# Three seams of a two-block transformer kernel in which the last down chunk and the norm are done stream by stream

### What does this kernel compute?

```python
def rms_norm(x, gain):
    xf = x.astype(jnp.float32)
    return (xf * lax.rsqrt(jnp.mean(xf * xf, axis=-1, keepdims=True) + RMS_EPS) * gain).astype(x.dtype)

def modulate_2(x, gain, shift, scale):
    return rms_norm(x, gain) * (1 + scale) + shift

def swiglu_2(h, w_in, w_out):
    a, b = jnp.split(h @ w_in, 2, axis=-1)
    return (jax.nn.silu(a) * b) @ w_out

# in second_block, for layer i, and for the latent stream (c: the context stream) alike
x_lat = x_lat + 0.5 * mod_l[:, 2] * swiglu_2(modulate_2(x_lat, norm_gain[i, 0], mod_l[:, 0], mod_l[:, 1]),
                                         ffn_a_in[i], ffn_a_out[i])
h_l = modulate_2(x_lat, norm_gain[i, 1], mod_l[:, 3], mod_l[:, 4])
h_c = modulate_2(x_ctx, norm_gain[i, 1], mod_c[3], mod_c[4])
o_l, o_c = na_hyena_mixer(h_l, h_c, ...) if i % 2 == 0 else retention_mixer(h_l, h_c, ...)
```

### What does the change do?

The last of the eight down chunks at the three seams is done for the first 256 columns (the latent stream) first and then for the other 256, in different halves of a bank. In between, TensorE takes the sums and the spread of the first stream's norm at fixed places among the second stream's matmuls. VectorE adds the residual of the first stream, scales its eight chunks, and adds the residual of the second stream behind chunk 3. The second stream's inverse root is formed behind chunk 6 of the first. The following products begin with 256 columns; the second stream's chunks are scaled after the low part of the second weight block is made. In `l0_1` the first block's products of the second stream follow at once; in `l1_0` the second block's products of the first stream come between; in `l1_1` the first four blocks (the queries) use the first stream alone, and the scaling of the second stream is spread over the first three of them. In the last body of the three down products the unit of the fourth slot stands ahead of the low part of the third slot. In the mixer of `l0` ScalarE keeps a finished half of a query or key block before it rounds the next weights. In the mixer of `b1` the unit of place 7 moves to place 8, behind the evacuation of the first value row. Some semaphores are merged.

```diff
+LEAD = {"l0_1": "l0_down1", "l1_0": "l0_down2", "l1_1": "l1_down1"}
...
 
+            def lead_norm(name, shift, following):
+
+                r, base, k = NORMS[name]
+                n = BASE[following] + 1
+                act.wait_ge(sem["lead_dve"], lead_dve(name, "added"))
+                act.wait_ge(sem["square_used"], base + 6 + CREDIT)
+                act.activation(SQ[:, 1, 0:256], X[:, 7, 0:256], ACT.Square).then_inc(sem["lead_act"], 1)
+                act.wait_ge(sem["lead_pe"], lead_pe(name, "sums"))
+                act.activation(small[:, 16:18], px[1][:, 0, 0:2], ACT.Sqrt, bias=small[:, 0:1], scale=1.0 / D).then_inc(sem["lead_act"], 1)
+                for c in range(k):
+                    act.wait_ge(sem["lead_dve"], lead_dve(name, "scaled", c))
+                    act.activation(Yh8[:, c, 0:256], TMP[:, c % 2, 0:256], ACT.Identity, bias=shift(c, 0)).then_inc(sem["lead_act"], 1)
+                    if c == 3:
+                        act.wait_ge(sem["dve_evac"], EVAC[LEAD[name]][1] + 8)
+                        act.activation(SQ[:, 1, 256:512], X[:, 7, 256:512], ACT.Square).then_inc(sem["square_ready"], 1)
+                    if c == 5:
+                        act.wait_ge(sem["square_used"], base + k + CREDIT)
+                        act.activation(small[:, 18:20], px[1][:, 1, 0:2], ACT.Sqrt, bias=small[:, 0:1], scale=1.0 / D)\
+                            .then_inc(sem["rms_ready"], 1)
+                    if c >= 4:
+                        if c == 4:
+                            act.wait_ge(sem[f"raw{n % 2}_in"], (n // 2 + 1) * 16)
+                            act.wait_ge(sem["pe_block"], n - 2 + CREDIT + 1)
+                        part = slice(512 * (c - 4), 512 * (c - 3))
+                        ins = act.activation(whi[:, n % 2, part], raw[:, n % 2, part], ACT.Copy)
+                ins.then_inc(sem["hi_ready"], 1)
+
+            def rest_hi(name, shift, chunks):
+
+                for c in chunks:
+                    act.wait_ge(sem["scaled"], NORMS[name][1] + c + 1)
+                    act.activation(Yh8[:, c, 256:512], TMP[:, c % 2, 256:512], ACT.Identity, bias=shift(c, 1)).then_inc(sem["y_hi"], 1)
+
             def squares(name):
 
...
             for i in range(1, HALVES):
                 h = i // 2 - 3
-                if i % 2:
-                    next_hi(i // 2)
                 for k in ((0, 1) if i == 1 else (i,)):
                     if L0_IN[k // 2][0] in "qk":
                         keep_qk(k)
+                if i % 2:
+                    next_hi(i // 2)
                 if i in (2, 4, 8, 11):
                     qk_root((2, 4, 8, 11).index(i))
                 if i >= 6 and i % 2 == 0:
...
             act.preload_act_table(ACT.Exp)
             for b in range(len(L1_IN)):
                 hi_static(BASE["l1_in"] + b + 2, BLK)
+                if b < 3:
+                    rest_hi("l1_1", lambda c, s: mod(2, 3, c, s), (2 * b + 2, 2 * b + 3))
                 if b == 3:
                     act.wait_ge(sem["decay_dve"], 1)
...
+            def lead_pair(down):
+
+                name = next(m for m in LEAD if LEAD[m] == down)
+                n = BASE[down] + 14
+                pe.wait_ge(sem["dve_evac"], EVAC[down][1] + 6)
+
+                def part(half, kt, stream):
+                    w, cols = slice(P * kt, P * kt + P), slice(256 * stream, 256 * stream + 256)
+                    return three(pg[1][:, stream, cols], whi[:, half, w], wlo[:, half, w], Hh[:, 11 * half + kt, cols], Hl[:, 11 * half + kt, cols],
+                                 half == 0 and kt == 0, half == 1 and kt == 10)
+                pe.wait_ge(sem["lo_ready"], n + CREDIT + 1)
+                for stream in range(2):
+                    for kt in range(11):
+                        last = part(0, kt, stream)
+                last.then_inc(sem["pe_block"], 1)
+                pe.wait_ge(sem["lo_ready"], n + CREDIT + 2)
+                for kt in range(11):
+                    last = part(1, kt, 0)
+                last.then_inc(sem["lead_pe"], 1)
+                lead_total(name)
+                for kt in range(11):
+                    if kt == 2:
+                        lead_sums(name)
+                    if kt == 5:
+                        lead_turn(name)
+                    last = part(1, kt, 1)
+                last.then_inc(sem["pe_block"], 1)
...
+            def lead_sums(name):
+
+                pe.wait_ge(sem["lead_act"], lead_act(name, "square"))
+                for t in range(2):
+                    m = pe.matmul(px[1][:, 0, t:t + 1], SQ[:, 1, P * t:P * t + P], ones[:, 0:1], start=False, stop=(t == 1))
+                m.then_inc(sem["lead_pe"], 1)
+
+            def lead_turn(name):
+
+                pe.wait_ge(sem["lead_dve"], lead_dve(name, "inverse"))
+                for t in range(2):
+                    m = pe.matmul(px[0][:, 0, P * t:P * t + P], small[:, 20 + t:21 + t].broadcast_to([P, P]), ident[:, :], start=True, stop=True)
+                m.then_inc(sem["lead_pe"], 1)
...
+            def lead_products(name, u, n, signal):
+
+                def part(kt, half, cols):
+                    w = slice(256 * kt + P * half, 256 * kt + P * half + P)
+                    return three(pg[u][:, half, cols], whi[:, n % 2, w], wlo[:, n % 2, w], Yh8[:, kt, cols], Yl8[:, kt, cols], kt == 0, kt == 7)
+
+                for kt in range(8):
+                    pe.wait_ge(sem["lead_dve"], lead_dve(name, "lo", kt))
+                    part(kt, 0, slice(0, 256))
+                    last = part(kt, 1, slice(0, 256))
+                    if kt == 4:
+                        rest_sums(name)
+                    if kt == 6:
+                        rest_turn(name)
+                if signal:
+                    last.then_inc(sem["pe_block"], 1)
+                return part
+
+            def lead_blocks(name, phase):
+
+                n, ebase = BASE[phase], EVAC[phase][1]
+                first, second, base = slice(0, 256), slice(256, 512), NORMS[name][1]
+                pe.wait_ge(sem["dve_evac"], ebase - 1)
+                pe.wait_ge(sem["lo_ready"], n + CREDIT + 1)
+                part = lead_products(name, 0, n, False)
+                pe.wait_ge(sem["dve_evac"], ebase)
+                pe.wait_ge(sem["lo_ready"], n + CREDIT + 2)
+
+                def other(kt, half, cols):
+                    w = slice(256 * kt + P * half, 256 * kt + P * half + P)
+                    return three(pg[1][:, half, cols], whi[:, 1, w], wlo[:, 1, w], Yh8[:, kt, cols], Yl8[:, kt, cols], kt == 0, kt == 7)
+                for kt in range(8):
+                    for half in range(2):
+                        other(kt, half, first)
+                for kt in range(8):
+                    pe.wait_ge(sem["y_lo"], base + kt + 1)
+                    for half in range(2):
+                        last = part(kt, half, second)
+                last.then_inc(sem["pe_block"], 1)
+                for kt in range(8):
+                    for half in range(2):
+                        last = other(kt, half, second)
+                last.then_inc(sem["pe_block"], 1)
+
             def product(name, first=0):
                 mode, blocks, tokens = INFO[name]
...
+                            four(j)
+                        four(3, (0,))
+                        lead_pair(name)
                         return
...
             def first_halves():
 
+                pe.wait_ge(sem["dve_evac"], evacuated("l0_down1")[1])
                 pe.wait_ge(sem["lo_ready"], base + CREDIT + 1)
+                part = lead_products("l0_1", 0, base, False)
                 for kt in range(8):
                     pe.wait_ge(sem["y_lo"], y_before("l0_1") + kt + 1)
                     for half in range(2):
-                        w = slice(256 * kt + P * half, 256 * kt + P * half + P)
-                        last = three(pg[0][:, half, :], whi[:, base % 2, w], wlo[:, base % 2, w], Yh8[:, kt, :], Yl8[:, kt, :],
-                                     kt == 0, kt == 7)
+                        last = part(kt, half, slice(256, 512))
                         if kt == 7:
                             last.then_inc(sem["mix_half"], 1)
...
                 pe.wait_ge(sem["lo_ready"], n + CREDIT + 1)
+                if b == 0:
+                    lead_products("l1_1", u, n, True)
+                    return
+                if b == 4:
+                    pe.wait_ge(sem["y_lo"], y_before("l1_1") + 8)
                 if kind == "v":
...
                 pe.matmul(px[0][:, 0, 0:256], ones[:, :], VS[:, :], start=True, stop=True).then_inc(sem["ret_var"], 1)
 
+            pe.wait_ge(sem["dve_evac"], EVAC["l1_down1"][1] + 7)
             for b in range(len(L1_IN)):
+                if b == 1:
+                    pe.wait_ge(sem["dve_evac"], evacuated("l1_down1")[1])
                 l1_block(b)
                 if b == 1:
...
-                        if last and name in ADA_MORE:
```

(145 more changed lines are left out.)

25 lines of the change are left out of this document (14 added, 11 removed).

### What did one profiled run look like?

The page is one execution under the profiler, slowest core; times in us unless marked ns, Lnnn a source line. Parts: engine busy times, 40 slices in busy tenths (PEclk is TensorE's granted clock), DMA queues, the critical chain, the costliest instruction groups (busy, mean ns, idle before and its releaser), DMA issues.

```text
span 2535.6 us, 38668 instructions
## 1 busy us (share of the span) xinstructions
PE 2449.5 (97%) x14394; PEld 2144.9 (85%) x14394; DVE 1512.8 (60%) x2431; ACT 890.2 (35%) x1088; POOL 381.1 (15%) x353
## 2 busy tenths in 40 slices
PE   6998989999999998999999999999999999999999
PEld 5998879999888887867788888778888789999999
DVE  7666767977877664355487876642222365555444
ACT  4443454454222223432232222232222232244443
POOL 2110531211111102332201111001110001000110
PEclk9999989999999999999999999999999999999999
DMA  7777736854655544211235555422222331234455
GB/s 282 275 261 269 257 130 208 273 201 166 213 195 185 176 157 149 72 63 50 83 117 193 195 180 179 163 83 99 95 79 95 105 133 67 67 117 166 167 175 171
DMA packets 79871, 400.08 MB, mean 158 GB/s; under 512 B 8816, under 2 KB 12912, under 8 KB 54704
## 3 DMA queue, kind: packets, MB, share of 16 engines
q1 hardware_dynamic: 77216, 393.39, 45.0%
q0 software_dynamic: 1056, 3.67, 0.5%
q10 hardware_dynamic: 1520, 1.95, 0.2%
HBM read 396.88 MB, written 2.10 MB: 157 GB/s over the span
## 4 chain that ended last, share of the span: by engine, by line
PE 85%; DVE 7%; ACT 3%; DMA 3%; issue 2%; POOL 0%; ACTq 0%; SPq 0%; DVEq 0%; POOLq 0%
PE pg L1100 24%; PE pg L1102 24%; PE pg L1101 24%; PE pg L1159 2%; PE pg L1161 2%; PE pg L1160 2%; DMA raw<-w_d 2%; DVE wlo L1864 1%; PE px L1795 1%; DMA raw<-w_t 1%; DVE TMP L2026 1%; DVE Yl L2017 1%; ACT whi L645 1%; PE px L1558 1%; PE pg L1597 1%
## 5 line engine op out<-in xcount | busy, mean ns | idle before, releaser
L1100 PE MATMUL pg<-Yh,whi 128*128 128x256 f32 (+1 forms) x2808 | 951.5, 339 | 34.6 <-DVE Yl L2017 18.6
L1101 PE MATMUL pg<-Yl,whi 128*128 128x256 f32 (+1 forms) x2808 | 941.1, 335 | 0.0
L1102 PE MATMUL pg<-Yh,wlo 128*128 128x256 f32 (+1 forms) x2808 | 940.8, 335 | 0.0
L1869 DVE TENSOR_TENSOR wlo<-raw,whi 128x2048 fp32r<-128x2048 f32 (+1 forms) x202 | 415.0, 2054 | 520.0 <-ACT whi L650 519.4
L1100 PEld LDWEIGHTS pg<-Yh,whi 128*128 128x128 f32 x2808 | 539.3, 192 | 99.5 <-issue 26.9
L1102 PEld LDWEIGHTS pg<-Yh,wlo 128*128 128x128 f32 x2808 | 539.1, 192 | 52.6
L1101 PEld LDWEIGHTS pg<-Yl,whi 128*128 128x128 f32 x2808 | 539.7, 192 | 51.6
L650 ACT ACTIVATE whi<-raw 128x2048 fp32r<-128x2048 f32 (+1 forms) x202 | 348.4, 1725 | 569.5 <-PE pg L1102 537.0
L1100 PE MATMUL pg<-Hh,whi 128*128 128x256 f32 (+1 forms) x1056 | 356.1, 337 | 6.5 <-DVE wlo L1869 4.4
L1102 PE MATMUL pg<-Hh,wlo 128*128 128x256 f32 (+1 forms) x1056 | 354.4, 336 | 0.0
L1101 PE MATMUL pg<-Hl,whi 128*128 128x256 f32 (+1 forms) x1056 | 354.4, 336 | 0.0
(11 more groups left out here) (328 smaller groups left out, 2349.6 us busy)
## 6 DMA issues: line engine op xcount, KB each, us to landing
raw<-w_t SPq DMA_DIRECT2D x194, 1024.0 KB, 5.0
ada<-w_ada SPq DMA_DIRECT2D x200, 512.0 KB, 3.6
raw<-w_d SPq DMA_DIRECT2D x96, 704.0 KB, 4.1
ADA<-w_ada SPq DMA_DIRECT2D x16, 512.0 KB, 14.5
NB<-na_bias POOLq DMA_DIRECT2D x8, 256.0 KB, 3.0
X<-x_t ACTq DMA_DIRECT2D x2, 512.0 KB, 16.3
spectrum<-HF POOLq DMA_DIRECT2D x1, 1024.0 KB, 11.1
X<-ctx_t SPq DMA_DIRECT2D x1, 1024.0 KB, 7.4
```

What stands on the lines that cost most here:

```text
L1100: pe.matmul(out, w_hi, y_hi, start=first, stop=False)
L1101: pe.matmul(out, w_hi, y_lo, start=False, stop=False)
L1102: return pe.matmul(out, w_lo, y_hi, start=False, stop=last)
L1869: dve.tensor_tensor(wlo[:, n % 2, 0:size], raw[:, n % 2, 0:size], whi[:, n % 2, 0:size].bitcast(F32), ALU.subtract)\
```

### How fast was the old version?

| | |
|---|---|
| time, median of three runs | 2532.59 us (2531.02 to 2532.93) |
| profiled execution | 2537.28 us, span 2535.6 us |
| TensorE busy | 2449.5 us (97%) |
| VectorE busy | 1512.8 us (60%) |
| ScalarE busy | 890.2 us (35%) |
| GpSimd busy | 381.1 us (15%) |
| share of TensorE in the chain that ended last | 85% |
| share of VectorE, ScalarE and DMA in it | 7%, 3%, 3% |
| TensorE's mean granted clock | 0.985 |

### Faster or slower?

Change in run time: -0.35%.

| | before | after |
|---|---|---|
| time, median of twelve runs | 2531.23 us (2526.56 to 2533.57) | 2521.60 us (2517.63 to 2529.76) |
| ratio, 95% interval | 1 | 0.9965 (0.9953 to 0.9976) |
| profiled execution | 2537.28 us, span 2535.6 us | 2521.01 us, span 2518.8 us |

The kernel is 9.6 us faster by the medians, about half of the 19 us that the prediction's terms add up to.

A forecast was written before the change was run, and what follows sets the result against it. The prediction took TensorE as the bound, starving at three seams from a down product into the next norm. Its terms summed to 19 us, 17 kept for handovers and half-width passes, giving 2515.5 us, range 2507 to 2524.

The forecast's parts named there:

- the seam into the mixer of `l1`: Third seam: second block opens about 11 us after the down product instead of 21.6, 10 us won.
- the seam into the first feed-forward of `l1`: Second seam: stream 1 is scaled under the second block's products, about 4 us won.
- the order in the two mixers: Second mixer: evacuation ahead of weight rounding, about 2 of 3.0 us; first mixer: value row's wait, about 1 us.
- the seam into the mixer of `l0`: First seam: stream 1 has nothing else to hide behind, VectorE paces it, about 2 us won.
- The largest term: Third seam, into the mixer of `l1`: 10 us won.
- The opening chain of the first stream: At the seams: residual, square, sums, root and spread of stream 0 hide behind stream 1's 33 matmuls, worth 4 us.
- Half a chunk: Scaling one stream's chunk, with the low part and ScalarE's turn: about 1 us, eight at 8 to 9 us.
- the prediction's strongest case against itself: Half chunks cost nearly full ones in handovers, leftover scaling delays mixers' weights, seams grow: near 2540 us.
- The sum: Seams and mixers together: 19 us won, 17 kept for handovers and half-width passes.

### Why the prediction had the direction right and the gain nearly twice too large

**The main cause of the outcome.** The kernel fell from 2531.2 to 2521.6 us, ratio 0.9965. It gained at the seam into the mixer of `l1` (with that seam put back alone the ratio was 0.9986, 0.21% worse), at the seam into the first feed-forward of `l1` (put back alone 0.9981, 0.16% worse) and by the order in the two mixers (put back alone 0.9981, 0.16% worse). It lost at the seam into the mixer of `l0`: with that one put back alone the kernel took 2517.2 us, ratio 0.9944, 0.21% better. These add up to 0.32%, beside the 0.35% measured. Each has an uncertainty of about 0.17%, so the times alone hardly lift the parts out of the noise, and the traces have to carry them. With one part put back, the stretch around the first of these seams (from a low part on VectorE ahead of it to one behind it; a low part is the remainder `wlo` of a weight block) grew by 8.7 us and the one around the second by 3.5, and TensorE's two waits in the mixers by 3.6 together. At the seam that lost, take the time from the start of the down product's last low part to the end of the first mixer block: it was 37.2 to 38.2 us in four executions with the new seam, and 34.6 and 35.6 us in the two with the old one.

**The step that failed: the seam into the mixer of `l0` was booked with 2 us won, and it costs 2 to 5.** By the stretch from the low part through the whole mixer it costs 2.2 us, by the times 4.4 to 5.3. The prediction saw that the second stream has nothing to hide behind there, and took VectorE's work as the pace. Two things were missed, both to be read from the diff.

- TensorE's first product waited there for all eight evacuations (VectorE's additions of a down chunk to the residual), while the last, the second stream's residual, comes behind chunk 3 of the first stream. TensorE started 1.73 us late, then ran for 3.4 us at the lower clock (0.51 granted), and reached the second stream's sums late; ScalarE's root, in the middle of the chunks, waited for the sums, and VectorE 3.46 us for the root. With the start moved ahead by waiting for seven evacuations, VectorE's wait was 0.80 us and the first mixer block ended 35.5 us after the low part. The Trainium skill, "Trainium Architecture — The Big Picture", section "Inside one NeuronCore", says that the engines have instruction streams of their own and meet only at semaphores; the trace agrees, and shows one wait carried through three engines.
- The 2.29 us low part of the second weight block stands between the streams. The prediction used it for the other seams, where the next block needs it, but here the first block needs the second stream first. With the early start and this low part moved to the end, the wait for the second stream fell from 2.56 to 0.92 us and the first mixer block ended after 33.2 us, 1.4 to 2.4 us ahead of the old seam. So the 2 us booked were there to be won, by an order that the change does not have. A part of this is the clock, which stayed at its higher level through the seam in that execution (a granted clock of 1.00, beside 0.92 with the early start alone). The kernel then took 2518.3 us, ratio 0.9950, which the times don't tell from the 0.9944 of the old seam.

**The largest term was too large in the time, but right in the trace.** The seam into the mixer of `l1` was booked with 10 us. From the last down matmul to the second block it fell from 21.6 to 10.1 us, and over a longer stretch 8.7 to 9.7 us were won; 4.2 of the 9.7 lie in TensorE's busy time, as the granted clock there rose from 0.93 to 1.00. In the time it was worth 5.3 us by the ratios and 6.9 by the medians, with an uncertainty of about 4 us: the 8.7 us lie within it, the 10 booked only by the medians. Behind the stretch no loss shows: the rest of the kernel took 460.4 to 463.1 us in the six executions with the new seam, 460.9 with the change itself, and 461.6 and 461.8 in the two with the old one. Both traces with the old seam come from executions 6 and 7 us above their kernel's median; what makes up the difference between trace and time stays open.

**The other terms held.** The opening chain of the first stream hides behind the second stream's matmuls: at the seam into `l1`'s mixer the inverse, the spread and the first chunk are done when the last down matmul ends, and the products go on at once (at the seam into `l0`'s mixer TensorE waits 0.89 us for the square in between). Half a chunk was put at about 1 us. VectorE's scalings show one full chunk in 1.70 us before and one half chunk in 0.91 us now, so the prediction's strongest case against itself, half chunks at nearly the price of full ones, did not come true. Two passes of halves are 0.12 us a chunk dearer than one pass, an estimate of 1 us over eight chunks from these rows (the kernel before, then the changed one):

```profile
975.11 0.87 DVE L2026 SCALAR_TENSOR_TENSOR TMP<-X,MOD,pg 128x256 f32<-128x256 f32 x2
...
976.81 0.87 DVE L2026 SCALAR_TENSOR_TENSOR TMP<-X,MOD,pg 128x256 f32<-128x256 f32 x2
```

```profile
980.58 0.48 DVE L2270 SCALAR_TENSOR_TENSOR TMP<-X,MOD,px 128x256 f32<-128x256 f32 x1
...
981.49 0.48 DVE L2270 SCALAR_TENSOR_TENSOR TMP<-X,MOD,px 128x256 f32<-128x256 f32 x1
```

The seam into `l1`'s feed-forward was booked with 4 us; put back alone it cost 4 us in the time and 3.5 in its stretch (59.63 against 56.17). The orders in the mixers were booked with 3 us and cost 4 when undone: TensorE's wait for the evacuation in the mixer of `l0` fell from 3.0 to 0.8 us, that for the value row in the mixer of `b1` from 2.4 to 1.0.

**The sum.** 10, 4, 2 and 3 us made 19, of which 17 were kept. By the runs with one part put back it is 5.3, 4, minus 5.3 and 4, or 8 us (0.32% of 2531 us). The term of the seam into `l0`'s mixer accounts for 7 of the 11 us between, the largest term for most of the rest. By the stretches and waits in the traces the four are 8.7, 3.5, minus 2.2 and 3.6, together 13.6 us; the measured 9.6 lie between the two sums. The time lies inside the range of 2507 to 2524 us although one term had the wrong sign; as far as that term goes, this is luck.

### What carries over to other kernels?

When a chain is split so that one half hides behind the other, list for each engine what its first instruction of the new order waits for, and take away every wait on something that the split has moved later: here one count too many on a semaphore kept three engines waiting. A root or sum that is taken in the middle of another engine's loop makes that loop wait for everything ahead of it on both other engines, so it must have slack on the way in. And work is ordered by what the next block needs first, seam by seam: the same 2.3 us of low weights stand ahead of the second stream at the two seams where the next product needs them, and at the seam into `l0`'s mixer, where it does not, they are better behind it.

### What did the runs show of the hardware?

TensorE's clock fell at the first seam after short waits. After 0.89 and then 1.73 us without a matmul, with 4.3 us of matmuls between them, 256-column matmuls followed each other in 0.21 us instead of 0.12, the lower of the two levels (1.2 instead of 2.4 GHz): from 966.94 to 970.32 us the granted clock was 0.51. With the early start it came later, from 978.67 to 982.06 us and again at 0.51, after waits of 0.97 and 2.56 us. With the second seam put back the lower pace began at 967.83 us, 1.3 us after a wait of 0.83 us, the only one in the 11 us before it. With the early start and the low part moved to the end, no matmul of the seam went at the lower level, although TensorE waited 0.83, 0.97 and 0.92 us in it. The Trainium skill, "TensorE: Matmul & The Clock Gate", section "What's actually happening", says that a gate sets the clock to one of two levels by how busy the engine has been; the two pitches agree.

The clock also made executions with the same instructions differ, by more than most parts of this change. In the mixer of `b1` the changed kernel and the one with only the third seam put back run the same work; their windows over it (columns as above):

```profile
261.51:375.35 113.84, 101.08 (x709) 89.55 (x709) 77.33 (x159) 57.25 (x108) 53.88 (x42) 0.94 0.57 207
```

```profile
262.13:380.23 118.10, 104.28 (x709) 91.65 (x708) 77.31 (x159) 57.15 (x108) 53.89 (x42) 0.91 0.56 200
```

The granted clock is 0.94 in one and 0.91 in the other, and the stretch 4.3 us longer, 3.2 of them in TensorE's busy time. So one trace against one trace doesn't give the gain of such a change, but the same stretch in several traces can: the third seam took 66.61 or 66.64 us in every execution that had the new one, and 76.30 and 75.38 in the two with the old one. Where the granted clock is 1.00 throughout, the same work repeats: from the end of the second seam's stretch to the start of the third's, all eight executions took 306.34 us.
